# AdaLN tiles of the FFN stages in a ring of their own: a two-layer hybrid decoder trunk

### What does this kernel compute?

```python
D_MODEL, SEQ, DEC_BATCH, DEPTH, FFN_DIM, N_SUB = 1024, 256, 8, 2, 2816, 3

def ada_norm(x, g, shift, scale):
    return rmsnorm(x, g) * (1 + scale) + shift

def swiglu(h, w_i, w_o):
    gt, up = jnp.split(h @ w_i, 2, axis=-1)
    return (jax.nn.silu(gt) * up) @ w_o
...
for l in range(DEPTH):
    mod = (c @ w_ada[l] + b_ada[l]).reshape(B, N_SUB, 3, D_MODEL)[:, :, :, None, :]
    h = ada_norm(x, norm_gain[l, 0], mod[:, 0, 0], mod[:, 0, 1])
    x = x + 0.5 * mod[:, 0, 2] * swiglu(h, w_ffn_in[l, 0], w_ffn_out[l, 0])
    h = ada_norm(x, norm_gain[l, 1], mod[:, 1, 0], mod[:, 1, 1])
    y, sa, scv, sh, sc = mixer_block(h, lb_all[l], s_a[l], s_cv[l], s_h[l], s_c[l], w_in[l], ...)
    x = x + mod[:, 1, 2] * y
    h = ada_norm(x, norm_gain[l, 2], mod[:, 2, 0], mod[:, 2, 1])
    x = x + 0.5 * mod[:, 2, 2] * swiglu(h, w_ffn_in[l, 1], w_ffn_out[l, 1])
...
return (rmsnorm(x, final_norm), ...)
```

### What was edited?

`ring`, eight 128 x 1024 float32 tiles, is laid into the memory that the FFN stages share with the mixer's tensors. The adaLN blocks whose matmuls run in FFN stages are loaded there, one `dma_start` per tile, mostly one behind each of several consecutive unit loads; they no longer take `raw` buffers. TensorE waits once for all eight tiles of such a block and multiplies them in one go, at one place in place of two. Before a tile of the ring is loaded, SyncE waits until the tile of the block before it, in the same place, has been used; for a stage's first block it also waits until TensorE is past the stage's unit 0 (first four tiles) or unit 8 (the others). ScalarE waits, in the output stage, for the stage's last ring block before it writes tensors that lie over the ring.

The mixer's third block, (l, 5), the gate of the mixer, moves to the output stage of the FFN ahead; (l, 4) moves to the end of that FFN's input stage. The mixer keeps (l, 6) and (l, 7), four tiles at a time through `raw`, behind units 10, 16, 29 and 71; the groups behind 44 and 53 are gone. The gate's scaling by VectorE moves to the mixer's unit 7. In all, 128 tiles outside the start are multiplied as before, in 20 places in place of 32.

```diff
--- before.py
+++ after.py
@@ -49,23 +49,27 @@
     return l * UNITS + BASE[stage] + k
 
 
-MIX_ADA = (10, 16, 29, 44, 53, 71)
+MIX_ADA = (10, 16, 29, 71)
 ADA_BLOCKS = [(0, 1), (0, 0)]
 ADA_FIRST = {}
+RING = 8
+RING_STAGES = []
 
 
 def plan_ada():
 
     for l in range(NL):
-        for stage, places, blocks in (
-                ("in0", (11, 20, 29, 38), [(l, 2), (l, 3)]),
-                ("out0", (3, 11), [(l, 4)]),
-                ("mix", MIX_ADA, [(l, 5), (l, 6), (l, 7)]),
-                ("in1", (11, 20, 29, 38), [(l, 8), (l + 1, 0)]),
-                ("out1", (3, 11), [(l + 1, 1)])):
+        for f, places, blocks in (
+                (0, (("in0", 16), ("in0", 28), ("in0", 41), ("out0", 11)), [(l, 2), (l, 3), (l, 4), (l, 5)]),
+                (1, (("in1", 18), ("in1", 36), ("out1", 11)), [(l, 8), (l + 1, 0), (l + 1, 1)])):
+            if f:
+                for n, place in enumerate(MIX_ADA):
+                    ADA_FIRST[(l, "mix", place)] = (8 * len(ADA_BLOCKS) + 4 * n, 4)
+                ADA_BLOCKS.extend([(l, 6), (l, 7)])
             blocks = [b for b in blocks if b[0] < NL]
-            for n, place in enumerate(places[:2 * len(blocks)]):
-                ADA_FIRST[(l, stage, place)] = 8 * len(ADA_BLOCKS) + 4 * n
+            RING_STAGES.append((l, f, len(ADA_BLOCKS), [unit_at(l, *p) for p in places[:len(blocks)]]))
+            for n, (stage, place) in enumerate(places[:len(blocks)]):
+                ADA_FIRST[(l, stage, place)] = (8 * (len(ADA_BLOCKS) + n), 8)
             ADA_BLOCKS.extend(blocks)
 
 
@@ -74,19 +78,41 @@
 
 def ada_done(l, stage, place):
 
-    n = ADA_FIRST.get((l, stage, place))
-    return None if n is None or n % 8 == 0 else n // 8
+    n, count = ADA_FIRST.get((l, stage, place), (0, 0))
+    return (n + count) // 8 - 1 if count and (n + count) % 8 == 0 else None
 
 
 def load_order():
 
-    groups = {unit_at(l, stage, place) + LOOK: n for (l, stage, place), n in ADA_FIRST.items()}
+    groups = {unit_at(l, stage, place) + LOOK: n for (l, stage, place), (n, _) in ADA_FIRST.items() if stage == "mix"}
     out = []
     for n in range(NL * UNITS):
         out.append(("m", n))
         if n in groups:
             out += [("a", groups[n] + i) for i in range(4)]
     return out
+
+
+def ring_order():
+
+    out, before = {}, None
+    for l, f, b0, places in RING_STAGES:
+        start = unit_at(l, f"in{f}", 0)
+        for j, at in enumerate(places):
+            for i in range(RING):
+                if j:
+                    after = places[j - 1] + 10 + i * (at - places[j - 1] - 5) // RING
+                else:
+                    after = start + (11 + i if i < 4 else HY + 5 + i)
+                out.setdefault(after, []).append((8 * (b0 + j) + i, before, (l, f) if j == 0 else None))
+            before = b0 + j
+    return out
+
+
+RING_LOADS = ring_order()
+RING_OF = {b0 + j: None for _, _, b0, places in RING_STAGES for j in range(len(places))}
+for _i, _b in enumerate(RING_OF):
+    RING_OF[_b] = _i
 
 
 LOADS = load_order()
@@ -276,6 +302,7 @@
             hidL = sb("hidL", [P, FT, NT], FR, c=c1)
             sil = sb("sil", [P, 2, UW], c=c1)
             hid = sb("hid", [P, 2, UW], c=c1)
+            ring = sb("ring", [P, RING, UC], c=c1)
         c2 = ctx.enter_context(ExitStack())
         XB = sb("XB", [P, 8, NT], c=c2)
         X = {"A": sb("xA", [P, 2, 4, NT], c=c2), "C": sb("xC", [P, 2, 2, NT], c=c2)}
@@ -319,6 +346,7 @@
 
         vd = nc.dram_tensor("v_rows", [NL, 2, H, NB, P], F).ap()
         landed = [sem(f"landed{i}") for i in range(RAW)]
+        ring_in = sem("ring_in")
         first_in = [sem(f"first_in{i}") for i in range(len(FIRST_GROUPS))]
         hi_done = sem("hi_done")
         lo_done = sem("lo_done")
@@ -475,7 +503,12 @@
 
         def in_mix(b):
 
-            return ADA_BLOCKS[b][1] in (5, 6, 7)
+            return ADA_BLOCKS[b][1] in (6, 7)
+
+        def ring_last(L, f):
+
+            b0, places = next((b, p) for l, g, b, p in RING_STAGES if (l, g) == (L, f))
+            return b0 + len(places) - 1
 
         def ada_bank(b):
 
@@ -551,6 +584,18 @@
                 else:
                     dst, src = r3(raw[:, s], KT), w_out[L, :, j * P:(j + 1) * P]
                 load(sp, "m", n, dst, src.rearrange("(k p) n -> p k n", p=P))
+
+            def ring_load(n, before, first_of):
+
+                b, i = n // 8, n % 8
+                l, k = ADA_BLOCKS[b]
+                if before is None:
+                    sp.wait_ge(S["ada_used"], FIRST)
+                else:
+                    sp.wait_ge(S["ada_used"], 8 * before + i + 1)
+                if first_of is not None and first_of != (0, 0):
+                    sp.wait_ge(unit_done, SLOTS + unit(first_of[0], f"in{first_of[1]}", 0 if i < 4 else HY))
+                sp.dma_start(ring[:, i], w_ada[l, i * P:(i + 1) * P, k * D:(k + 1) * D]).then_inc(ring_in, 16)
 
             for n in range(13):
                 ada_load(n)
@@ -572,6 +617,8 @@
                     in_load(L, 1, k - BASE["in1"])
                 else:
                     out_load(L, 1, k - BASE["out1"])
+                for args in RING_LOADS.get(n, ()):
+                    ring_load(*args)
             for t in range(2):
                 for half in range(2):
                     if half:
@@ -619,6 +666,10 @@
                     if n < FIRST:
                         pe.wait_ge(first_in[FIRST_OF[n]], 16 * len(FIRST_GROUPS[FIRST_OF[n]]))
                         tile = first[:, n, :]
+                    elif b in RING_OF:
+                        if kt == 0:
+                            pe.wait_ge(ring_in, 16 * RING * (RING_OF[b] + 1))
+                        tile = ring[:, kt, :]
                     else:
                         has_landed(pe, "a", n)
                         tile = raw[:, raw_of("a", n), :]
@@ -629,9 +680,8 @@
                     last.then_inc(S["ada_used"], 1)
 
             def ada_group(L, stage, k):
-                n = ADA_FIRST.get((L, stage, k))
-                if n is not None:
-                    ada_units(n, 4)
+                if (L, stage, k) in ADA_FIRST:
+                    ada_units(*ADA_FIRST[(L, stage, k)])
 
             def add_squares(L, sub, k):
                 wait(pe, "sq_ready", L, sub * KT + k)
@@ -942,7 +992,7 @@
                             last = mm3(ps, s, k * P, yH[:, k], yL[:, k], k == 0, k == KT - 1)
                     last.then_inc(unit_done, 1)
                     if u == 2:
-                        wait(pe, "ada_turned", 0, ADA_BLOCKS.index((L, 4)))
+                        wait(pe, "ada_turned", 0, ADA_BLOCKS.index((L, 5)))
                         pe.wait_ge(rows_in, (L + 1) * 32)
                         for j in range(4):
                             tr(AUX[0][:, j * 32:j * 32 + 24], crow[:, j * P:(j + 1) * P], ident[0:24, 0:24])
@@ -1321,6 +1371,8 @@
                 final = (L, f) == (NL - 1, 1)
                 load_sqrt(L)
                 l, sub = (L, 1) if f == 0 else (L + 1, 0)
+                if final:
+                    wait(act, "ada_used", 0, 8 * ring_last(L, f) + 7)
                 for k in range(U_OUT):
                     split_hi(act, unit(L, so, k) + LOOK)
                     if k % 3 == 0 and k:
@@ -1665,7 +1718,7 @@
                 wait(dve, "mod_ready", 0, b)
                 if k % 3 == 1:
                     gains(l, k // 3)
-                if k % 3 == 2:
+                if k in (2, 8):
                     gates(l, k // 3)
 
             def gains(L, sub):
@@ -2043,6 +2096,7 @@
                             .then_inc(S["rows_evac"], 1)
 
                     if u == EARLY_AT["A_abs"]:
+                        gates(L, 1)
                         wait(dve, "fb", L, 3)
                         wait(dve, "fb_s", L, 3)
                         V_(v.tensor_single_scalar(x0, z[:, :, :], 0.0, ALU.min))
```

### What did one profiled run look like?

How to read it: one execution, slowest core, us unless ns; L and a number is a source line. 1 busy time by engine, 2 the same in 40 slices (tenths; PEclk the granted TensorE clock), 3 DMA queues, 4 the chain that set the end, 5 groups by cost and what they waited for, 6 DMA issues and landing times.

```text
span 1476.6 us, 33211 instructions
## 1 busy us (share of the span) xinstructions
PE 1440.7 (98%) x14126; PEld 1373.2 (93%) x14126; DVE 948.2 (64%) x1572; ACT 754.0 (51%) x1145; POOL 140.8 (10%) x155
## 2 busy tenths in 40 slices
PE   6999999999999999999999999999999999999998
PEld 4999999998989999999999999999898899999998
DVE  3655546789965777555575545578997667855553
ACT  2554435765446466444464444467642555644443
POOL 1030000023320120000000000001233102000000
PEclk9999999999999999999999999999999999999999
DMA  9689897688796676888957889877789857578661
GB/s 340 199 242 268 234 262 210 185 250 241 213 261 193 179 200 181 244 247 250 256 163 220 230 244 268 230 193 220 225 239 255 249 152 202 166 217 230 183 188 41
DMA packets 460036, 323.75 MB, mean 219 GB/s; under 512 B 11219, under 2 KB 435707, under 8 KB 459890
## 3 DMA queue, kind: packets, MB, share of 16 engines
q1 hardware_dynamic: 452240, 299.96, 72.0%
q0 software_dynamic: 6880, 20.41, 5.0%
q10 hardware_dynamic: 770, 1.27, 0.2%
HBM read 313.29 MB, written 8.37 MB: 218 GB/s over the span
## 4 chain that ended last, share of the span: by engine, by line
PE 84%; DVE 8%; DMA 3%; issue 2%; SPq 1%; ACT 1%; DVEq 0%; ACTq 0%
PE bank L464 26%; PE bank L465 25%; PE bank L466 25%; PE bank L627 4%; DVE wlo L429 3%; DMA raw<-in_w_ada 2%; SPq L517 1%; DMA first<-in_w_ada 1%; ACT whi L421 1%; PE bank L819 1%; PE bank L838 0%; DVE qA L1571 0%; PE bank L639 0%; DMA raw<-in_w_ffn_in 0%; DVE scA L1932 0%
## 5 line engine op out<-in xcount | busy, mean ns | idle before, releaser
L429 DVE TENSOR_TENSOR wlo<-raw,whi 128x1024 fp32r<-128x1024 f32 (+1 forms) x436 | 530.1, 1230 | 354.3 <-ACT whi L421 353.3
L464 PE MATMUL bank<-hH,whi 128*128 128x264 f32 x2048 | 590.3, 288 | 0.3 <-DVE wlo L429 0.3
L465 PE MATMUL bank<-hL,whi 128*128 128x264 f32 x2048 | 582.9, 285 | 0.0
L466 PE MATMUL bank<-hH,wlo 128*128 128x264 f32 x2048 | 582.3, 284 | 0.0
L421 ACT ACTIVATE whi<-raw 128x1024 fp32r<-128x1024 f32 (+1 forms) x436 | 444.0, 1034 | 229.9 <-PE bank L466 164.6
L464 PEld LDWEIGHTS bank<-hH,whi 128*128 128x128 f32 x2048 | 388.1, 190 | 16.3 <-issue 14.6
L465 PEld LDWEIGHTS bank<-hL,whi 128*128 128x128 f32 x2048 | 388.5, 190 | 0.0
L466 PEld LDWEIGHTS bank<-hH,wlo 128*128 128x128 f32 x2048 | 386.5, 189 | 0.0
L464 PE MATMUL bank<-hidH,whi 128*128 128x264 f32 x704 | 201.5, 286 | 0.0
L466 PE MATMUL bank<-hidH,wlo 128*128 128x264 f32 x704 | 200.0, 284 | 0.0
L465 PE MATMUL bank<-hidL,whi 128*128 128x264 f32 x704 | 199.5, 283 | 0.0
(11 more groups left out here) (321 smaller groups left out, 1664.3 us busy)
## 6 DMA issues: line engine op xcount, KB each, us to landing
raw<-in_w_ffn_in SPq DMA_DIRECT2D x176, 512.0 KB, 5.4
raw<-in_w_ada SPq DMA_DIRECT2D x128, 512.0 KB, 4.5
raw<-in_w_in SPq DMA_DIRECT2D x120, 512.0 KB, 5.3
raw<-in_w_ffn_out SPq DMA_DIRECT2D x64, 512.0 KB, 6.2
raw<-in_w_ffn_out SPq DMA_DIRECT2D x32, 384.0 KB, 6.3
first<-in_w_ada SPq DMA_DIRECT2D x16, 512.0 KB, 12.2
raw<-in_w_out SPq DMA_DIRECT2D x16, 512.0 KB, 5.1
out<-st POOLq DMA_DIRECT2D x12, 512.0 KB, 5.0
```

The lines of the kernel that those rows point to most:

```text
L429: nc.vector.tensor_tensor(wlo[:, s, 0:w], raw[:, r, 0:w], whi[:, s, 0:w].bitcast(F), ALU.subtract).then_inc(lo_done, 1)
L464: nc.tensor.matmul(out, a, rh, start=start, stop=False)
L465: nc.tensor.matmul(out, a, rl, start=False, stop=False)
L466: return nc.tensor.matmul(out, b, rh, start=False, stop=stop)
```

### How fast was the old version?

| | us |
|---|---|
| median of 3 runs (lowest to highest) | 1475.31 (1470.7 to 1477.07) |
| span of the profiled execution | 1476.6 |
| TensorE busy | 1440.7 (98%) |
| VectorE busy | 948.2 (64%) |
| ScalarE busy | 754.0 (51%) |
| GpSimd busy | 140.8 (10%) |
| 128 DMAs of `w_ada` to `raw`, median from issue to landing | 4.5 |
| 176 DMAs of `w_ffn_in` to `raw`, median from issue to landing | 5.4 |

### What was predicted before the run?

TensorE was taken to bound the kernel, only holes in its row being worth time. Mixer holes with clock 9.4, FFN holes 1, operand changes 1, less 2 for VectorE waits: about 9.5 us, so 1466 us, range 1459 to 1475.

### What happened to the run time?

Change in run time: -0.41%.

The changed kernel takes 1468.25 us (median of 9 runs, 1465.36 to 1471.19); the kernel before takes 1475.31 us in the 9 runs beside it. The ratio is 0.9959 with a 95% interval of 0.9949 to 0.9968, that is 0.41% or some 6 us faster (the two medians differ by 7.1 us). The spans of the two profiled executions differ by more, 1476.6 against 1465.4 us. Each run of the kernel before is listed 1.8 us over the span of its core, so the profiled one took about 1478.4 us (an estimate), longer than all nine; the size of the gain is read from the medians and the ratio.

The account below looks back on a forecast made before the run.

Parts of the forecast that it names:

- the over 0.5% that had been held more likely: Whole kernel: faster by over 0.5%, chance 0.57, against 0.37 for within 0.5% and 0.06 for slower.
- the allowance for waits: VectorE, busy 14.84 of 15 us at 390 to 405 us: 1 to 2 us of the gain may return as waits.
- The mixer's hole behind unit 44: Mixer, each layer: TensorE's wait for late adaLN tiles should go, 3.1 us plus 1.6 us of clock; 9.4 us in all.
- the clock loss behind them: The 15 us after the mixer's hole: clock granted 0.89 against 1.00 before it, 1.6 us more in each layer.
- The change of operands: TensorE's adaLN groups, 20 in place of 32: 0.1 us saved for each change of operands, 1 us in all.
- The holes in the FFN stages: FFN stages: TensorE's holes from late adaLN tiles in shared raw buffers go too, about 1 us.
- The bursts of ring tiles: Six ring blocks in an FFN 0: bursts starve the weight stream, 3 us each, 1484 us; chance of slower 0.06.
- The buffers ahead: Weight stream during ring bursts: five units of lookahead should absorb the queue's lag of some 8 us.
- The forecast's delay of 8 us for the queue: DMA during a ring burst: 7.9 MB in 20 us exceeds 252 GB/s, so the queue falls some 8 us behind.

### Why was the prediction right, and where its sum was not?

The main cause of the gain is that TensorE goes over to the adaLN matmuls and back 20 times in place of 32. Each merging of two groups of four tiles into one of eight saves 0.36 us in the records: two groups of four cost 2 x 2.08 us, one of eight costs 3.80 us. Twelve of them are 4.3 us of a gain of about 6 us. Run against this: with the ring kept and each block multiplied as two groups of four, the kernel took 1471.57 us (ratio to the kernel before 0.9982), against 1468.25 us (0.9959) with groups of eight; 3.3 us of the gain were gone, and the weight loads' idle time was back at 22.6 us in 56 times (before: 22.8 in 55; with groups of eight 17.2 in 43). The Trainium skill, TensorEngine Tiling (Array Packing), Key Properties, says that going from one tiling mode to another drains TensorE. The traces here are in line with that: the adaLN matmuls use 32 columns of the array and the weight matmuls 128, and at each passage a start is 0.22 to 0.23 us after the last in place of 0.12 us. The adaLN matmuls are also float32 and the others fp32r; no run separates the two, so what makes up the price is open, and only the price for each group is shown.

Point by point:

- The time was forecast as 1466 us and measured as 1468.25 us, faster as forecast, but by 0.41% and not by the over 0.5% that had been held more likely. What the gain was made of was not as forecast, and that the time came so near is luck in part: the shortfall of one term was nearly made up by the low size given to another and by the allowance for waits.
- The mixer's hole behind unit 44 (9.4 us of the forecast sum of 9.5, for two holes of some 3 us and the clock loss behind them) is the step that failed: that taking away the stop of TensorE for a late `w_ada` tile would give back its length. The hole did go in the trace. In layer 0 unit 44 with its group fell from 9.15 to 3.67 us, 3.4 us more than the 2.08 us of the removed group, and unit 45 gave 1.1 us. But units 47 and 48 took 3.5 us longer: TensorE waited 1.9 us for `xC`, a tensor that VectorE makes, and the granted clock was 0.92 over 405 to 420 us. In layer 1, 4.6 us came and 1.3 us went back. So 9.1 us came, near the forecast, and 4.8 us went back. The changed kernel with the third block put back into the mixer, waits for its tiles and all, took 1468.16 us, so the mixer's part of the gain is about nothing in the medians (ratio 0.9952, interval 0.9932 to 0.9972, beside 0.9959; a part of 2 to 3 us is not excluded). The forecast also took the hole's size from one execution at the slow end: there it was 3.1 and 2.9 us; with the third block put back it was 1.8 and 2.4 us, and in the trace of the kernel before with only VectorE's state step later, nothing and 2.0 us. The kernel before with only its mixer groups moved from units 44 and 53 to 53 and 60 had no long hole either, and its time stayed (ratio 0.9993).
- The reason, besides the hole's size, is a second limit in parallel with it. VectorE's step for the samples' state stood 3.59 us for GpSimd and a DMA, and the work behind it came late to TensorE; as long as TensorE was itself late by the hole, that did not show. Moving that step later, from unit 45 to 47, gave 3.5 us on the changed kernel (1464.79 us; 5 us by the ratios, 0.9925 against 0.9959), nothing on the kernel before (ratio 1.0006), and together with the moved groups 3.1 us on the kernel before (ratio 0.9979). The traces show only about 1.3 us of this at units 44 to 48, so its full path is not shown. The forecast had set 2 us aside for such waits, from VectorE's 14.84 busy us of 15; the load was seen, the size was too small by more than half, and the wait was not for load but for order: VectorE was idle in it.
- The change of operands was a term of 1 us, at 0.1 us a group. It measured 0.36 us a group, 4.3 us in all.
- The holes in the FFN stages, forecast as 1 us, were 0.8 us at unit 20 of the first FFN and are gone.
- The bursts of ring tiles, the strongest way to the other side, filled the DMA engines (share 1.01 at 290 GB/s from 107 to 130 us) and delayed no matmul: TensorE was busy 23.00 of 23 us, and the units without a group behind or ahead of them took 2.90 us each. The buffers ahead absorbed it, as forecast. The forecast's delay of 8 us for the queue does not follow from its rate: 7.9 MB take 31 us at 252 GB/s, 11 us more than the 20 us there were, and 27 us at the 290 GB/s that the burst reached.

4.3 us and 0.8 us leave about 1 us of the gain (2 us by the medians), within what the runs of one kernel differ by (the mixers of two profiled executions with the same adaLN work, the kernel before and the one with the third block put back, differ by 4.7 us together). It is not resolved further.

### What carries over to other kernels?

A hole in the bounding engine's row, with the clock loss behind it, is at most what its removal gives. Ask which of its inputs would have come late had the engine been on time, and look above all for an engine that stands idle, in order, in front of them; here a hole of some 3 us and a wait that was to cost up to 3.5 us lay side by side: moving the one or the other alone changed no time (ratios 0.9993 and 1.0006), and both together did (0.9979). Look at the hole in more than one execution before its length goes into a sum. Count how often TensorE goes over to small matmuls of another shape and back, and batch them: the idle row of the weight loads (22.8 us in 55 times before, 17.2 us in 43 after) follows the count.

### What did the runs show of the hardware that was not expected?

A passage from 128-column fp32r matmuls to 32-column float32 matmuls and back cost TensorE about 0.36 us beside the matmuls (2.08 us for 32 records, twice that less 3.80 us for 64), though its row shows next to no idle time; only the starts and the weight loads' row show it. A tile load of 512 KB took a median of 6.6 us to land in the ring and 4.5 us in `raw`; still no wait of TensorE for a ring tile stands in the trace, and 8.2 us of waits for `raw` tiles stand in that of the kernel before.
